# A 16-column transpose of the identity after the small matmul groups in and before the first up projection

**Profile.** One profiled execution on the slowest core, in us unless ns is written; L12 is line 12 of the kernel. 1 busy time (PEld: TensorE's weight loads), 2 busy tenths in 40 slices (PEclk: granted clock), 3 DMA queues, 4 the chain that ended last, 5 costly groups with the idle time before them and its releaser, 6 DMA issues.

```text
span 3114.9 us, 43155 instructions
## 1 busy us (share of the span) xinstructions
PE 3004.3 (96%) x18048; PEld 2602.3 (84%) x18048; DVE 1813.3 (58%) x1777; ACT 1261.9 (41%) x1207; POOL 320.1 (10%) x465
## 2 busy tenths in 40 slices
PE   8899999997999999999898999998999999999998
PEld 3488777876999999888687888877888999999886
DVE  1376777787677775544445436664555555555444
ACT  0133555434444444343523333334344343434343
POOL 1000000001000000000105907630000000000000
PEclk9899999998999999999899998999999999999999
DMA  9776777895666655565545652225655555555554
GB/s 362 276 276 266 280 283 282 304 355 192 232 235 230 224 214 187 207 216 203 191 149 187 214 204 76 77 88 178 241 188 179 199 190 190 198 191 204 210 210 172
DMA packets 109853, 666.49 MB, mean 214 GB/s; under 512 B 23472, under 2 KB 25680, under 8 KB 33296
## 3 DMA queue, kind: packets, MB, share of 16 engines
q1 hardware_dynamic: 101584, 626.96, 55.6%
q0 software_dynamic: 8144, 37.74, 3.2%
HBM read 647.26 MB, written 17.39 MB: 213 GB/s over the span
## 4 chain that ended last, share of the span: by engine, by line
PE 91%; DVE 3%; DMA 2%; ACT 2%; issue 1%; POOL 0%; SPq 0%; DVEq 0%; ACTq 0%; POOLq 0%
PE acc L1975 27%; PE acc L1977 27%; PE acc L1976 27%; PE ms L2049 3%; PE tp L2024 1%; DVE w_lo L1243 1%; DMA ada<-ada_stream 1%; DMA w_raw<-w_stream 1%; PE ms L2426 1%; PE acc L2455 0%; PE acc L2465 0%; DMA w_raw<-ada_stream 0%; ACT w_hi L782 0%; PE ms L2425 0%; ACT bias_rows L913 0%
## 5 line engine op out<-in xcount | busy, mean ns | idle before, releaser
L1243 DVE TENSOR_TENSOR w_lo<-w_raw,w_hi 128x2048 fp32r<-128x2048 f32 x484 | 1108.4, 2300 | 733.8 <-ACT w_hi L782 714.9
L782 ACT ACTIVATE w_hi<-w_raw 128x2048 fp32r<-128x2048 f32 x484 | 922.4, 1914 | 983.3 <-DMA w_raw<-w_stream 980.9
L1975 PE MATMUL acc<-h2T_hi,w_lo 128*128 128x256 f32 x2816 | 785.2, 279 | 0.0
L1976 PE MATMUL acc<-h2T_lo,w_hi 128*128 128x256 f32 x2816 | 784.2, 278 | 0.0
L1977 PE MATMUL acc<-h2T_hi,w_hi 128*128 128x256 f32 x2816 | 784.2, 278 | 0.0
L1977 PEld LDWEIGHTS acc<-h2T_hi,w_hi 128*128 128x128 f32 x2816 | 532.3, 189 | 0.0
L1976 PEld LDWEIGHTS acc<-h2T_lo,w_hi 128*128 128x128 f32 x2816 | 531.4, 189 | 0.0
L1975 PEld LDWEIGHTS acc<-h2T_hi,w_lo 128*128 128x128 f32 x2816 | 529.3, 188 | 0.1
L1975 PE MATMUL acc<-w_hi,hid_lo 128*128 128x512 f32 x704 | 275.1, 391 | 6.0 <-DVE w_lo L1243 6.0
L1976 PE MATMUL acc<-w_lo,hid_hi 128*128 128x512 f32 x704 | 274.5, 390 | 0.0
L1977 PE MATMUL acc<-w_hi,hid_hi 128*128 128x512 f32 x704 | 274.4, 390 | 0.0
(11 more groups left out here) (515 smaller groups left out, 3949.7 us busy)
## 6 DMA issues: line engine op xcount, KB each, us to landing
w_raw<-w_stream SPq DMA_DIRECT2D x484, 1024.0 KB, 4.8
ada<-ada_stream SPq DMA_DIRECT2D x64, 1024.0 KB, 6.9
w_raw<-ada_stream SPq DMA_DIRECT2D x32, 1024.0 KB, 5.4
g_dram<-gates_out SPq DMA_DIRECT2D x12, 512.0 KB, 7.0
gates_in<-g_dram POOLq DMA_DIRECT2D x12, 512.0 KB, 6.1
bias_rows<-b_in POOLq DMA_DIRECT2D x18, 256.0 KB, 6.1
x_res<-x POOLq DMA_DIRECT2D x2, 2048.0 KB, 13.4
g_dram<-gate_stage SPq DMA_DIRECT2D x8, 512.0 KB, 6.0
```

What stands on the lines that cost most here:

```text
L782: sc.activation(whi[:, s % 4], raw[:, s % 4], ACT.Copy).then_inc(hi_made, 1)
L1243: v.tensor_tensor(wlo[:, s % 4], raw[:, s % 4], whi[:, s % 4].bitcast(F32), ALU.subtract).then_inc(lo_made, 1)
L1975: mm(o, sl, mh, start=start, stop=False, skip_group_check=share)
L1976: mm(o, sh, ml, start=False, stop=False, skip_group_check=share)
```

**Starting point.**

- median of three runs: 3117.09 us (3106.76 to 3120.44)
- the profiled execution: 3116.75 us, span 3114.9 us
- PE busy: 3004.3 us, 96% of the span
- DVE, ACT busy: 58%, 41%
- PE's share of the chain that ended last: 91%, of which L1975 to L1977 have 27% each
- first up projection: about 767 to 1283 us of the span
- second up projection: from about 2371 us, last matmul at 2863 us

**Reference program.**

```python
def first_block(...):
    cond = jax.nn.silu(c)
    mod = cond @ w_ada + b_ada                    # six vectors of 2048
    sh1, sc1, gt1, sh2, sc2, gt2 = split(mod, 6)
    ...
    x = x + gt1 * rms_norm(y, g_post_mix)
    h = rms_norm(x, g_pre_ffn) * (1.0 + sc2) + sh2
    y = conv_ffn(h, w_up, w_conv, b_conv, w_down)
    return x + gt2 * rms_norm(y, g_post_ffn)

def conv_ffn(h, w_up, w_conv, b_conv, w_down):
    z = h @ w_up                                  # 256 x 2048 by 2048 x 11264, the "up projection"
    z = causal_conv_of_3(z, w_conv) + b_conv
    gate, val = split(z, 2)
    return (gelu(gate) * val) @ w_down            # 256 x 5632 by 5632 x 2048
```

**Patch.** A function `kick` issues one fp32 transpose with 16 stationary columns of the identity, into a corner of `ms[1]` that nobody reads. It is called after the transposes ahead of groups 0, 1 and 2 wherever `quarters` is used (the first up projection and the first chunk of the second block's input projection), and after each of the four `mod_product`s between chunks of the first up projection: ten calls.

```diff
+            def kick():
+
+                tr(ms[1][0:16, 0:P], ident[:, 0:16], ident[:])
+
             def quarter(src, n):
@@
                     for n in ((0, 1), (2,), (3,), ())[g]:
                         pe.wait_ge(sem("x_normed"), count + n + 1)
                         r.append(quarter(y, n))
+                    if g < 3:
+                        kick()
                     copied(r[g])
                     copied(r[g] + 1)
@@
             for n in range(4):
                 up_pairs(2)
                 mod_product(macc3[n % 2], n * 4)
+                kick()
             up_pairs(1)
             pe.wait_ge(sem("mod_cols"), 4)
             turn([(mcol[:, 48:64], 0)])
```

**Outcome.** Run time stayed within half a per cent, down by 0.16%.

| | before | after |
|---|---|---|
| median | 3117.24 us (22 runs, 3106.76 to 3123.53) | 3113.28 us (22 runs, 3104.37 to 3120.07) |
| ratio after / before | | 0.9984, 95% interval 0.9976 to 0.9992 |
| profiled execution, its span | 3116.75, 3114.9 us | 3111.49, 3109.7 us |
| first fp32r matmul of the first up projection to the transpose of `mod_cols` | 458.5 us (767.03 to 1225.54) | 455.3 us (767.14 to 1222.40) |

The change made the kernel 0.16% faster, some 4 to 5 us. The predicted time was 3101 us. The last matmul of the first up projection starts at 1269.1 us in the trace before (not near 1283 us) and at 1267.6 us in the trace after.

The account below looks back on a forecast made before the run. TensorE's spacing between matmul starts was taken to bound the first up projection. 15.7 to 18 us gained, about 1.2 us for ten kicks and perhaps a microsecond back gave net about 16 us: 3101 us, range 3094 to 3115.

Parts of the forecast that it names:

- The step that failed: First up projection: the 16-column transpose, repeated behind the first chunk's turns and each `mod_product`, takes the slow stream to fast.
- the term of 3840 matmuls: First up projection: 20 of 22 chunks run slow, 20 x 4 x 48 = 3840 matmuls, gaining 15.7 to 18 us.
- The price per matmul: First up projection's fp32r stream: a gain of 4.1 to 4.7 ns per matmul, from rates around the transpose and two windows.
- The cost of a kick: At each added transpose: 0.08 to 0.15 us each, about 1.2 us for ten.
- The microsecond expected back in the second block's first input chunk: Second block's first input chunk: the kicks there may give back a microsecond.
- The named rival: First up projection: kick toggles or fails behind one-column matmuls; only parts gain, 5 to 9 us, about 3110 us; no chance given.

**Why the prediction was wrong.**

The prediction was that the one transpose with 16 stationary columns that is already in the kernel turns the stream of fp32r matmuls from 117.8 to 113.3 ns per matmul, that repeating it behind every interruption would do so for 3840 matmuls, and that the kernel would take 3101 us, some 16 us less. It took 3113.28 us, against 3117.24 before, ratio 0.9984 (0.9976 to 0.9992). The time lies inside the stated range of 3094 to 3115 us, at its slow end, but that is luck and no support for the mechanism: of the forecast gain the runs show a quarter to a third. In what follows, slow is 117.8 and fast is 113.3 ns per matmul; a turn is a group of plain fp32 transposes ahead of a weight group, a `mod_product` is four fp32 matmuls with one moving column, a kick is one added transpose, and a bare kick is one directly between two fp32r streams.

**The main cause.** The added transpose does not put the stream into its fast rate; the stream comes out of it at either rate. In the changed kernel's trace one of the four long stretches behind a `mod_product` became fast (768 matmuls, 3.4 us), with 48 more behind the second group of turns; the other three stayed slow, and so did the 1056 matmuls behind the third group of turns. The old transpose ahead of the last two chunks, which had left the stream fast, now left 384 matmuls slow and lost 1.7 us. So 816 matmuls gained where 3840 were counted on, and 384 lost. The net 432 at 4.5 ns are 1.9 us; the seven kicks in this stage cost 0.4 us, and the first up projection indeed ends 1.5 us earlier.

**The step that failed** is that the transpose, repeated in the same form behind everything that seems to leave the stream slow, makes each stretch behind it fast; in the sum it is the term of 3840 matmuls, and 816 gained and 384 lost were found in its place. The observation under it was right: the rate changed at that transpose. The cause read into it, that its form sets the rate, came from one event. The changed kernel's own trace holds the counter-example, the same transpose with a slow stream on both sides. With a kick behind every chunk, six of six bare kicks took a fast stream to the slow rate, and four of six took a slow one to the fast rate. The old transpose does the same over the eight traces: in the three where a fast stream met it (a kick behind every chunk, two matmuls as the kick, the waits for an empty pipeline) it left a slow one each time, and in the five where a slow stream met it, a fast one three times. In all, this transpose between two streams turned fast to slow in 9 of 9 cases and slow to fast in 7 of 11. So a chain of fast stretches, had it come, would have cost the 384 matmuls behind the old transpose their fast rate. With two fp32 matmuls as the kick, two of four stretches behind a `mod_product` were fast. Over the changed kernel, the one with a kick behind every chunk and the one without kicks behind the turns, a `mod_product` with its transpose was followed by the fast rate 6 times in 12; a `mod_product` alone, in two traces of the kernel before, 0 times in 8. These are few traces, and the places in one trace are not independent draws.

**The price per matmul was right.** The two rates are 4.5 ns apart, within the 4.1 to 4.7 of the forecast. When the kernel of before was made to wait for its own small matmuls instead, all five long stretches ran fast, the stage up to the old transpose took 445.3 us instead of 458.5 in its one trace, though the four restarts behind the `mod_product`s were 1.8 us longer in sum. The weight stream and the splitting on VectorE held it back little: waiting for `w_lo` rose from 4.3 to 5.1 us. The forecast of about 16 us was the value of the fast rate in every stretch, and the kick reaches few of them. For the whole kernel even those waits are not shown to pay: 3099.74 us against 3113.34 for the kernel before, measured beside it, but a ratio of 0.9981 with an interval of 0.9961 to 1.0000. Six of the ten runs, at a granted clock of 0.982 to 0.983, have a median of 3098.8 us against 3105.6 for the five of the kernel before at 0.981; the other four, at 0.978 to 0.979, have 3114.5 against 3114.0 for the other fourteen. Why these four gained nothing stays open, as none of them was traced.

**The cost of a kick was right behind the turns and too high behind a `mod_product`.** The forecast was 0.08 to 0.15 us. From the start of the last group of turns to the next fp32r matmul it is 0.79 us without and 0.90 us with the kick, 0.11 us; from the start of a `mod_product` it is 0.81 and 0.83 to 0.84 us, so 0.02 to 0.03 us. Ten kicks cost about 0.8 us, not 1.2. The microsecond expected back in the second block's first input chunk did not come: its groups kept their 232 ns per matmul, and each restart there took 1.13 us instead of 1.02.

**The named rival was the better reading.** A kick that toggles between two rates, for 5 to 9 us and 3110 us, comes nearer to the measured time and to what bare kicks do (16 changes of rate in the 20 cases above), though behind a `mod_product` it is no toggle either.

**What the stream does not account for.** Against the first trace of before the changed one gains 3.2 us up to the old transpose and loses 1.7 us behind it, 1.5 us net. Against a second trace of the unchanged kernel, whose 1056 matmuls behind the turns ran fast by themselves, the changed one is 3.2 us longer in this projection. The measured gain of 4 to 5 us (2.5 us at the near end of its interval) is larger than either. The traced executions differ by 5.2 us, but that arises elsewhere: a stretch of 384 matmuls that starts at 1602.75 us in one trace starts at 1602.76 in the other, and the whole difference comes between 1851 us, still the same in both, and the start of the second up projection (2382.4 and 2377.2 us), where the change adds nothing. The granted clock has its part in it, as these windows of PE before and after show:

```profile
2100.00:2150.00 50.00, 40.54 (x158) 0.83 0.47 163
...
2100.00:2150.00 50.00, 43.26 (x181) 0.90 0.50 185
```

That is 3.5 us of full clock. The 22 runs of each kernel show two groups as well. Nine of the changed kernel took 3104.4 to 3109.6 us at a mean clock of 0.982 to 0.983, the other thirteen 3111.5 to 3120.1 us at 0.979 to 0.980. Of the kernel before two took less than 3110 us and twenty 3113.7 us or more; their clocks are not on record. The medians below 3110 us are 3106.0 after and 3107.5 before, those above it 3114.6 and 3117.4. So within a group the change is worth 1.5 to 2.8 us, in line with the 1.5 us of the traces, and the rest of the 4 to 5 us goes with how many executions fell into the group with the higher clock. In two further sets of 19 runs the kernel before had five in that group each. Whether the change alters that share is not shown. Nor was it measured how often each stretch falls fast over many executions; the two other kernels with a kick and a mixture of rates, and the one without kicks behind the turns, measured 0.9999, 0.9998 and 0.9987, each with an interval that includes 1.

What decides a restart is not settled. The changed kernel gave the same rates twice, the kernel before did not, and with three kicks taken out other ones of the later kicks were followed by the fast rate, 125 us further on. The fine timing at which the stream resumes would fit all of this, but no run tests it. That an empty pipeline makes the fast rate reliable was tried in one traced execution and is not shown.

The Trainium skill ("TensorE: Matmul & The Clock Gate", section "Back-to-back issue gap") says that in a stream of weight loads and matmuls both together set the spacing. The window of 1000 to 1050 us of the kernel before has 426 weight loads beside 427 matmuls, and no run here separates the two. The same section gives an isolated matmul N / 2.4 + 2.5 ns, an estimate of 109.2 ns for 256 columns by that page. The traces show neither rate at that figure: 113.3 and 117.8 ns at the same granted clock of 1.00.

**What to carry to other kernels.**

A stream of equal matmuls can hold two steady rates 4% apart with the same instructions, busy share and granted clock, so compare the count of matmuls in equal windows between interruptions before calling a stage bound by TensorE. One change of rate at one instruction is an event and not a mechanism: look for the same instruction elsewhere, or trace the kernel twice, before the effect is multiplied by the number of places. And when a change acts through such a shift of rate, count the stretches it has switched in the new trace, those it has switched back included; the total time, with a spread of 17 us over one kernel's runs, can't tell. Before a difference of a few microseconds is put down to a change, compare the granted clock of the executions, stage by stage: here a stretch that has nothing to do with the change was worth 8.4 us.

**What was not expected of the hardware.**

The fp32r stream with 256 moving columns ran at 113.3 or 117.8 ns per matmul, both at a granted clock of 1.00, kept its rate for up to 1056 matmuls without interruption in the first up projection and for 4080 in the second, and in the first up projection, once the clock was full, changed it only where small fp32 matmuls or transposes came between. A wait for weights did not have to come first. Some places were steady: the 4080 matmuls of the second up projection, behind two small fp32 matmuls, ran at 113.3 ns in all eight traces, and 96 ahead of them at 117.8. One transpose with 16 stationary columns between two streams turned a fast stream slow in 9 of 9 cases and a slow one fast in 7 of 11.

The outcome of an interruption is repeatable in part: two traces of the changed kernel agreed in every stretch and to 0.07 us over 455 us, while two traces of the unchanged kernel differed in one stretch of 1056 matmuls, worth 4.7 us.

Executions of one kernel fall near two values of the mean granted clock. The kernel that waits for its pipeline took 3097.5 to 3100.1 us at 0.982 to 0.983 and 3110.9 to 3118.8 us at 0.978 to 0.979, so part of any difference of this size lies in the clock. Between 1880 and 1920 us the clock was 1.00 in the two traces at 0.982 and 0.79 in the six others, which stand at 0.979 to 0.981.
